# A third buffer for the scaled scores of windowed attention

## What was changed

The groups use three buffers in turn. Two are the halves of `sc`, as before. The third is the first four rows of `hT`, a tensor that holds the transposed, normalised input, last read by the query, key and value projections and next written for the second expert layer's router. The mask of group g waits for the transposes of group g - 3 where it waited for those of group g - 2.

```diff
+        def score_rows(g):
+
+            return hT[:, 0:REP, :] if g % 3 == 2 else sc[:, g % 3]
...
                         for kt in range(NT):
                             last = tr(ps[:, 4 + place // 2, SEQ * (place % 2) + P * kt:SEQ * (place % 2) + P * kt + P],
-                                      sc[:, g1 % 2, place, P * kt:P * kt + P])
+                                      score_rows(g1)[:, place, P * kt:P * kt + P])
...
-                        act_(sc[:, g % 2, place], sc[:, g % 2, place], ACT.Exp, bias=st[:, place:place + 1],
+                        act_(score_rows(g)[:, place], score_rows(g)[:, place], ACT.Exp, bias=st[:, place:place + 1],
...
                     dve.wait_ge(S("scores_ps"), g + 1)
-                    if g >= 2:
-
-                        dve.wait_ge(S("pT_ps"), g - 1)
+                    if g >= 3:
+
+                        dve.wait_ge(S("pT_ps"), g - 2)
                     then(dve, v.scalar_tensor_tensor(
-                        sc[:, g % 2], ps[:, scores_bank(g):scores_bank(g) + 2, :]
+                        score_rows(g), ps[:, scores_bank(g):scores_bank(g) + 2, :]
...
-                    link(v.reduce_max(st[:, 0:4], sc[:, g % 2], X))
+                    link(v.reduce_max(st[:, 0:4], score_rows(g), X))
...
-                    then(dve, v.tensor_tensor(sc[:, g1 % 2], sc[:, g1 % 2],
+                    then(dve, v.tensor_tensor(score_rows(g1), score_rows(g1),
                                               st[:, 4:8].unsqueeze(2).broadcast_to([P, REP, SEQ]), ALU.mult),
                          "probs_ready")
```

## The computation

```python
def windowed_attention(h, w_qkv, sink, w_out, cos, sin):
    qkv = h @ w_qkv
    q, k, v = ...                       # 16 query heads, 4 key and value heads, 64 wide
    s = jnp.einsum("bnqkgd,bnjkd->bnkgqj", qb, kb) * (HEAD_DIM ** -0.5)
    s = jnp.where(valid[None, :, None, None], s, -jnp.inf)
    m = jnp.maximum(jnp.max(s, axis=-1, keepdims=True), sink_l)
    e = jnp.exp(s - m)
    p = e / (jnp.sum(e, axis=-1, keepdims=True) + jnp.exp(sink_l - m))
    o = jnp.einsum("bnkgqj,bnjkd->bnqkgd", p, vb).reshape(B, S, qd)
    return o @ w_out

x = x + gate * windowed_attention(h, ...)
h = rms_norm(x, ffn_norm_g[1]) * (1 + scale) + shift
x = x + gate * ec_moe(h, ...)           # 16 experts, 3 x 4 MB of weights each
```

## Where the time went without the edit

| what | before |
|---|---|
| time, median of 3 | 1752.13 us (1750.24 to 1756.29) |
| the profiled execution's own time | 1748.86 us |
| its span in the trace | 1747.1 us |
| TensorE matmul busy | 1354.8 us (78%) |
| VectorE busy | 439.7 us (25%) |
| ScalarE busy | 223.3 us (13%) |
| transferred | 640.13 MB, mean 366 GB/s |
| chain that ended last | DMA 47%, PE 43%, DVE 8%, ACT 1%, issue 1% |

### Profiler output for the unedited kernel

The page is one execution under the profiler, slowest core; times in us unless marked ns, Lnnn a source line. Parts: engine busy times, 40 slices in busy tenths (PEclk is TensorE's granted clock), DMA queues, the critical chain, the costliest instruction groups (busy, mean ns, idle before and its releaser), DMA issues.

```text
span 1747.1 us, 25665 instructions
## 1 busy us (share of the span) xinstructions
PE 1354.8 (78%) x11264; PEld 732.8 (42%) x11264; DVE 439.7 (25%) x1014; ACT 223.3 (13%) x470; POOL 25.7 (1%) x46
## 2 busy tenths in 40 slices
PE   7999666665666679897766666756699888999997
PEld 4745332332323234453323333322346655655553
DVE  1674211013100023643101000000026465322122
ACT  2122000000000021531000000000022234100001
POOL 0000000000000000000000000000020000000000
PEclk9998888888988799998788888777799998999999
DMA  9998999999999999949999999999971325899996
GB/s 375 368 362 343 428 423 427 423 426 424 425 424 426 425 407 330 363 171 402 424 426 424 426 424 426 424 427 422 421 247 48 145 109 201 347 420 421 420 421 262
DMA packets 89485, 640.13 MB, mean 366 GB/s; under 512 B 8508, under 2 KB 8508, under 8 KB 43296
## 3 DMA queue, kind: packets, MB, share of 16 engines
q1 hardware_dynamic: 85712, 625.85, 87.3%
q0 software_dynamic: 3664, 12.64, 2.1%
HBM read 637.40 MB, written 1.96 MB: 366 GB/s over the span
## 4 chain that ended last, share of the span: by engine, by line
DMA 47%; PE 43%; DVE 8%; ACT 1%; issue 1%; SPq 0%; DVEq 0%
PE ps L2154 41%; DMA ring<-in_moe_w_up 31%; DMA ring<-in_moe_w_down 13%; DVE work L2857 3%; PE ps L2157 2%; DMA ring<-in_attn_w_qkv 1%; DMA ring<-in_fc_w_in 1%; DMA ring<-in_ada_w 1%; ACT work L2525 1%; DVE work L803 0%; DVE work L784 0%; DVE work L788 0%; SPq L322 0%; DVE xn L1901 0%; DVE x L2824 0%
## 5 line engine op out<-in xcount | busy, mean ns | idle before, releaser
L2154 PE MATMUL ps<-ring,work 128*32 128x256 f32 (+3 forms) x7696 | 763.4, 463 | 325.8 <-DMA ring<-in_moe_w_gate 147.5
L2154 PEld LDWEIGHTS ps<-ring,work 128*32 128x32 f32 (+2 forms) x7696 | 352.3, 132 | 715.7 <-issue 276.8
L2525 ACT ACTIVATE work<-ps 128x256 f32<-128x256 f32 (+3 forms) x171 | 79.0, 466 | 1208.7 <-PE ps L2154 1021.9
L2964 DVE TENSOR_TENSOR work<-work,ps 128x256 f32<-128x256 f32 x32 | 13.5, 421 | 624.5 <-ACT work L2525 624.5
L2154 PE MATMUL ps<-work 32*128 32x256 f32 (+7 forms) x1098 | 148.7, 435 | 10.7 <-ACT work L2525 7.8
L2154 PEld LDWEIGHTS ps<-work 32*128 32x128 f32 (+4 forms) x1098 | 86.5, 193 | 71.2 <-issue 54.7
L2154 PE MATMUL ps<-ring,hT 128*128 128x512 f32 (+1 forms) x224 | 92.4, 572 | 4.2 <-DMA ring<-in_attn_w_qkv 3.1
L2154 PE MATMUL ps<-ring,condT 128*32 128x512 f32 x560 | 74.0, 645 | 2.8 <-DMA ring<-in_ada_w 2.8
L2157 PE MATMUL ps<-const,work 128*128 128x128 f32 (+1 forms) x392 | 62.4, 288 | 12.0 <-DVE work L803 6.4
L2154 PE MATMUL ps<-work,xn 128*128 128x128 f32 (+2 forms) x448 | 68.3, 306 | 1.8 <-DVE work L1911 1.6
L2154 PE MATMUL ps<-hT,ring 128*128 128x256 f32 x288 | 64.0, 381 | 2.3 <-DVE hT L2738 1.7
(11 more groups left out here) (305 smaller groups left out, 651.8 us busy)
## 6 DMA issues: line engine op xcount, KB each, us to landing
ring<-in_moe_w_up SPq DMA_DIRECT2D x64, 2048.0 KB, 18.1
ring<-in_moe_w_down SPq DMA_DIRECT2D x128, 1024.0 KB, 15.9
ring<-in_moe_w_gate SPq DMA_DIRECT2D x63, 2048.0 KB, 16.8
ring<-in_moe_w SPq DMA_DIRECT2D x102, 1024.0 KB, 10.2
ring<-in_ada_w SPq DMA_DIRECT2D x70, 1024.0 KB, 10.6
ring<-in_w_in SPq DMA_DIRECT2D x10, 1024.0 KB, 17.4
ring<-in_fc_w_in SPq DMA_DIRECT2D x6, 1024.0 KB, 16.0
ring<-in_attn_w_qkv SPq DMA_DIRECT2D x6, 1024.0 KB, 20.3
```

Of the source, the lines that this page charges most:

```text
L2154: return pe.matmul(out, lhsT, rhs, start=start, stop=stop, skip_group_check=True)
L2525: return nc.scalar.activation(out, in_, f, **kw)
L2964: v.tensor_tensor(hid, act, ps[:, 5, 0:SEQ], ALU.mult).then_inc(S("hid_ready"), 1)
```

## Forecast, written ahead of the run

The prediction took a round trip between VectorE and TensorE as the bound, not transfers or one engine. About 3.7 of 4.5 us in four waits would come back: 1752.1 - 3.7 = 1748.4 us, range 1745.4 to 1751.8 us.

## Timing with the edit

The kernel needs nearly the same time, 0.26% less.

| what | before | after |
|---|---|---|
| time, median of 20 runs each | 1752.57 us (1747.82 to 1756.29) | 1749.24 us (1742.10 to 1752.32) |
| ratio, with 95% interval | | 0.9974 (0.9965 to 0.9983) |
| the profiled execution's own time | 1748.86 us | 1748.59 us |
| its span in the trace | 1747.1 us | 1746.8 us |
| head groups, first transposes to the gate's product | 757.80 - 705.72 = 52.08 us | 754.10 - 706.57 = 47.53 us |

The ratio stands for 4.6 us less (3.0 to 6.1 us); the two medians by themselves differ by 3.3 us. The two profiled executions differ by 0.3 us alone. Such a pair can't carry the verdict, since single executions spread over 8.5 us before and 10.2 us after. What the traces can tell is what happens in a stage. The eight head groups are counted from 0 here.

A forecast was written before the change was run, and what follows sets the result against it.

The forecast's parts named there:

- The round trip: Eight head groups: VectorE idles 1.28 us until TensorE's transposes free a score buffer; masks follow each other at 6.02 us.
- The gain is TensorE's idle time before its transposes: Head groups: TensorE ends the stage, so its idle time before transposes counts, 6.4 us over five waits, not all saved.
- The last wait: Last of TensorE's five waits before transposes: 1.88 us stays, as VectorE waits for column sums TensorE makes between its products.
- The other four waits: TensorE's waits before transposes except the last: together 4.5 us, about 3.7 us expected back, nothing more from the fifth group.
- The saving lasts: From head groups to end: no transfers 750 to 760 us, later expert weights set the pace, so 3.7 us reaches the end.
- The other side: TensorE, 3 us earlier at its weights, meets unfinished transfers and a lower clock, losing the saving and 2 us more: 1754 us.

The follow-up runs named there:

- the changed kernel's second trace: The changed kernel run once more with no edit, against the kernel before: 1747.29 us in the median of 12, ratio 0.9969 (0.9954 to 0.9984).

## Afterwards

### Why the prediction was right, and what it sized wrongly

The main cause: before four of the eight masks VectorE no longer waits 1.28 us for TensorE to empty one of two score buffers, which makes the stretch of the attention groups 4.6 us shorter (52.1 to 47.5 us from the first transposes to the gate's product, traces with the old and the new wait, losses by a lower granted clock subtracted). The kernel became 4.6 us faster (ratio 0.9974, 0.9965 to 0.9983; the medians alone differ by 3.3 us); with nothing but the old wait put back it stood at 1.0002 (0.9990 to 1.0015).

- Predicted time 1748.4 us, range 1745.4 to 1751.8 us; measured 1749.24 us beside a kernel before at 1752.57 us. A change within 0.3% was called the likeliest, and 0.26% less came, with an interval from 0.17 to 0.35%. The times can't tell a gain of 3.7 us, as predicted, from one of 4.6 us.
- The round trip: that VectorE idled 1.28 us before the mask for the transposes of what it had just normalised. Right for four masks, those of groups 3 to 6 (counted from 0), where two masks followed each other at 6.02 us before and at 4.79 us after (the mask of group 6 still waits 0.46 us, for its scores); not for "each of the eight". The masks of groups 2 and 7 waited 4.36 and 3.05 us before and wait 3.79 and 3.04 us after, for their scores.
- The gain is TensorE's idle time before its transposes, not VectorE's. Right. With the old wait restored for the last two groups VectorE idled 1.52 us for 0.46 us ahead of the mask of group 6 and was 1.1 us later from there on, and TensorE's waits stayed at 3.3 us.
- The last wait, 1.88 us, stays because VectorE waits for column sums first. Right. It was 1.89 us in both traces of the changed kernel, and with the copy of the sums moved behind the normalisation it was gone.
- The other four waits were put at 4.5 us together, with 3.7 us of them coming back. This is the term that was mis-sized. Without a low clock they are 1.62 + 1.71 + 1.61 + 0.95 = 5.9 us (one trace, with the old wait put back), and 5.9 - 1.4 = 4.5 us came back. What stays was mis-sized too, at 4.5 - 3.7 = 0.8 us for 1.4 us; the two errors go against each other, and that the sum came within 1 us is in part luck. The row that misled was a wait of 0.32 us in the trace of before. TensorE ran at a mean granted clock of 0.63 of full in 4 us around it, its products took 3.59 us for 2.21 us, and these 1.4 us had eaten the wait. With the old wait put back the clock there was 1.00 and the wait 1.71 us. The forecast took that one trace's small wait as the kernel's own. The neighbours at 1.62 and 1.61 us could have raised the doubt.
- The saving lasts, since transfers stand still before the output projection and then set the pace. Right as far as shown: the first loads and the first expert weights were issued 3.7 us earlier in the trace of after, 3.0 us of it were left at the last wait for weights of the second expert layer (1258.26 against 1261.30 us), and the timed gain of 4.6 us is the size of the shorter head groups. It isn't one for one in every execution: in four of five traces the lead or lag at the output projection was still there at that wait within 0.7 us, but in the changed kernel's second trace a lead of 1.4 us was gone. The interval of the timed gain, 3.0 to 6.1 us, excludes a loss of most of it but not of a third, nor some additional gain.
- The other side, late weights and a denser stretch at a lower clock. Late weights cost 0.27 and 1.43 us in the changed kernel's two traces, but 0.47 us with the old wait put back and 0 in the trace of before; this happens ahead of the first transposes. Low-clock stretches of about 1.7 us fell into the head groups with the old wait and with the new. In the stream from 800 to 850 us the granted clock was lower after (0.77 against 0.83), but there transfers set the pace, and they moved 427 against 417 GB/s. None of this turned the result.

The profiled spans, 0.3 us apart, look like a gain given back. In the last 500 us TensorE's products lost to the clock in different places (after against before): the last expert's products took 14.59 us against 13.29 us, one stretch at about 1350 us 8.37 us against 10.02 us, and the gathering of tokens for the next expert layer at about 1478 us 5.76 us against 3.81 us. That last stretch came again at 5.77 us in the second trace of the changed kernel and at 5.91 us with the column copy moved; it stood at 3.81 us with the new wait in the first groups only, and at 4.81 us with the old wait put back. So it is neither in every trace with the new wait nor in those alone, and whether an earlier start makes it likelier is open. Over 20 executions the gain is there whatever it costs.

The Trainium skill, page "TensorE: Matmul & The Clock Gate", section "Terms", puts the penalty of a throttled stretch at about its time multiplied by (1 - K/N), K of N clock pulses being passed. For TensorE's own work the trace of before agrees: an estimate by that page's formula, with the mean of 0.63 over 4 us taken for K/N, gives (1 - 0.63) x 4 = 1.5 us, and the products took 1.4 us more (3.59 against 2.21 us). None of it reached the stage's end here, since the wait behind it was 1.4 us smaller (0.32 against 1.71 us).

### What to carry to other kernels

When engines hand a buffer round in a ring and one stands idle for as long as the next one's step takes, one more buffer can take that step out of the period (6.02 to 4.79 us here); the worth is the idle time of the engine that ends the stage, until that engine is full (4.6 us here, not the sum of VectorE's waits). Before summing waits from one trace, look at the granted clock around each: a slow stretch in front of a wait hides in it, and in an execution without that stretch the wait is larger. Compare repeated groups with each other; the one that is out of line (0.32 us among 1.6 us) is to be explained before it is added.

### What was not expected of the hardware

A lower granted clock need not cost time. In the trace of before it took 1.4 us more of TensorE's time at 714 to 718 us and the transposes behind it started no later (6.12 us after the ones before them, as at full clock); in the traces with a stretch of 1.6 to 1.7 us among the output products, where TensorE is full, the stage became longer by all of it. So a kernel whose waits are removed should have fewer places where such a stretch is free; no run here tests that.
